# Issuing the stores of the output tiles from GpSimd, behind its sum, in place of SyncE

### What is the reference?

```python
for i in range(DEPTH):                       # DEPTH = 2
    h = rms_norm(x, pre_norm_g[i])
    if i % 2 == 0:
        y = even_mixer(h, ...)               # block-sparse attention and a pooling mixer, then @ w_out
    else:
        y = odd_mixer(h, ...)                # state-space layer and a convolution module, then @ w_out
    x = x + rms_norm(y, post_norm_g[i])

def rms_norm(x, g):
    return x * lax.rsqrt(jnp.mean(x * x, axis=-1) + EPS) * g
```

### Which lines change?

The wait on the sum and the store move from SyncE's program to GpSimd's, right behind the sum. GpSimd's other loads (weights) already go by its own queue. SyncE keeps the load of the next residual tile, which stands behind `outa` in the list and waits for the same semaphore `o_x` (the first `xl` behind tile i waits for `o_x >= i + 1`).

```diff
--- before.py
+++ after.py
@@ SyncE's program
                     elif k == "outa":
                         l, b, tt = it[1:]
                         i = 32 * l + 16 * b + tt
-                        e.wait_ge(o_x, i + 1)
-                        if l == 0:
-                            e.dma_start(out=x1_d[b, tt * 128:(tt + 1) * 128, :], in_=yv[tt % 2]).then_inc(y_st[tt % 2], 16)
-                        else:
-                            e.dma_start(out=phase_rows(out_d, b, tt), in_=yv[tt % 2]).then_inc(y_st[tt % 2], 16)
                         if i == 31:
                             made(e, ("out", 0, 1, 15, 1))
@@ GpSimd's program
                         e.tensor_tensor(out=yv[tt % 2], in0=yv[tt % 2], in1=xb[(32 + i) % 3][:], op=ALU.add).then_inc(o_x, 1)
+                        e.wait_ge(o_x, i + 1)
+                        if l == 0:
+                            e.dma_start(out=x1_d[b, tt * 128:(tt + 1) * 128, :], in_=yv[tt % 2]).then_inc(y_st[tt % 2], 16)
+                        else:
+                            e.dma_start(out=phase_rows(out_d, b, tt), in_=yv[tt % 2]).then_inc(y_st[tt % 2], 16)
```

### What does the profiler show before the change?

The page is one execution under the profiler, slowest core; times in us unless marked ns, Lnnn a source line. Parts: engine busy times, 40 slices in busy tenths (PEclk is TensorE's granted clock), DMA queues, the critical chain, the costliest instruction groups (busy, mean ns, idle before and its releaser), DMA issues.

```text
span 1904.4 us, 26960 instructions; the slowest of 8 cores (1887.3 to 1904.4 us)
## 1 busy us (share of the span) xinstructions
PE 1438.7 (76%) x7672; PEld 667.1 (35%) x7672; DVE 932.8 (49%) x1371; ACT 701.4 (37%) x1158; POOL 646.6 (34%) x622
## 2 busy tenths in 40 slices
PE   1667889868899997666699967667998557884595
PEld 0333433333334333223244423334554224431142
DVE  1643333354425333576546537773444467553653
ACT  2543444355544443333323423331234232322321
POOL 2211333322124223554433225561221243543144
PEclk9887999978999999888799988887999679986598
DMA  8355533762223113743344546769762658855355
GB/s 185 115 136 116 90 67 61 115 146 91 88 56 84 34 36 91 181 158 119 108 101 100 116 118 202 205 185 219 182 166 87 188 158 232 252 170 172 116 171 172
DMA packets 182814, 256.50 MB, mean 135 GB/s; under 512 B 24168, under 2 KB 137576, under 8 KB 181776
## 3 DMA queue, kind: packets, MB, share of 16 engines
q1 hardware_dynamic: 122976, 174.20, 29.6%
q0 software_dynamic: 14128, 34.43, 12.9%
q10 hardware_dynamic: 45568, 46.16, 9.0%
HBM read 203.38 MB, written 82.61 MB: 150 GB/s over the span
## 4 chain that ended last, share of the span: by engine, by line
PE 50%; DVE 15%; issue 12%; DMA 8%; ACT 6%; POOL 5%; ACTq 2%; SPq 1%; DVEq 1%; POOLq 0%
PE pR L1074 12%; PE pR L929 12%; PE pR L1054 4%; PE pXY L1031 3%; PE pS L1003 3%; DVE prep L1575 2%; PE pR L941 2%; DMA buf<-conv 2%; POOL prep L1780 2%; DVE tb L1667 2%; PE pZ L1074 2%; DMA buf<-g 1%; POOL ost L1773 1%; PE pS L1008 1%; DVE pvs L1627 1%
## 5 line engine op out<-in xcount | busy, mean ns | idle before, releaser
L929 PE MATMUL pR<-hT,Wr 128*128 128x512 bf16 x1280 | 322.0, 403 | 20.5 <-DVE t L1459 9.6
L1074 PE MATMUL pR<-hT,buf 128*128 128x512 bf16 x1120 | 262.0, 385 | 3.2 <-DVE hT L1590 3.2
L1368 ACT ACTIVATE PTt<-pS,biasb 128x1024 bf16<-128x1024 f32 (+3 forms) x160 | 157.7, 986 | 160.0 <-PE pS L1008 96.3
L929 PEld LDWEIGHTS pR<-hT,Wr 128*128 128x128 bf16 x1280 | 125.7, 103 | 176.6 <-issue 65.1
L1780 POOL TENSOR_TENSOR prep<-prep,xb 128x1024 f32<-128x1024 f32 x64 | 156.0, 2438 | 51.9 <-DVE prep L1575 27.8
L1054 PE MATMUL pR<-Wr 128*128 128x512 bf16 x448 | 128.9, 440 | 47.2 <-DVE prep L1575 37.4
L1074 PEld LDWEIGHTS pR<-hT,buf 128*128 128x128 bf16 x1120 | 108.9, 99 | 124.5 <-issue 13.2
L1737 POOL TENSOR_TENSOR ul<-ul 128x526 f32<-128x526 f32 (+3 forms) x80 | 88.6, 1108 | 182.5 <-ACT ul L1350 172.8
L1824 POOL TENSOR_TENSOR cws<-wsc,buf 128x512 bf16<-128x512 f32 x64 | 88.6, 1385 | 133.2 <-DVE wsc L1631 130.4
L1388 ACT ACTIVATE prep<-pR 128x512 bf16<-128x512 f32 x94 | 56.0, 596 | 186.6 <-PE pR L1054 178.3
L1223 ACT ACTIVATE tb<-pR 128x512 f32<-128x512 f32 x120 | 71.5, 596 | 127.9 <-PE pR L929 65.0
(11 more groups left out here) (243 smaller groups left out, 2513.4 us busy)
## 6 DMA issues: line engine op xcount, KB each, us to landing
xb<-x SPq DMA_DIRECT2D x96, 512.0 KB, 5.1
x<-prep SPq DMA_DIRECT2D x32, 512.0 KB, 3.7
buf<-cs ACTq DMA_DIRECT2D x128, 128.0 KB, 4.5
out<-prep SPq DMA_DIRECT2D x32, 512.0 KB, 3.6
Wr<-e_w POOLq DMA_DIRECT2D x40, 256.0 KB, 7.9
buf<-o_w POOLq DMA_DIRECT2D x40, 256.0 KB, 5.7
buf<-mat ACTq DMA_DIRECT2D x64, 160.0 KB, 3.9
buf<-conv ACTq DMA_DIRECT2D x64, 160.0 KB, 5.1
```

Of the source, the lines that this page charges most:

```text
L929: ins = e.matmul(rb(it), lhsT=w[:, q, :], rhs=hT[:, q, c * 512:(c + 1) * 512], start=(q == 0), stop=(q == 7))
L1074: ins = e.matmul(rb(it), lhsT=w1[n % 8][:, q, :], rhs=hT[:, q, c * 512:(c + 1) * 512], start=(q == 0), stop=(q == 7))
L1368: e.activation(out=PT[g % 2][:, :, off:512], in_=pS[:, :].rearrange("p (h t) -> p h t", h=2)[:, :, off:512], func=AF.Exp, scale=scale, bia ...
```

### How fast was the old version?

| quantity | value |
|---|---|
| median of 3 runs (lowest to highest) | 1910.43 us (1901.63 to 1910.99) |
| the profiled execution: its own time | 1906.62 us |
| its span, slowest core | 1904.4 us |
| busy: PE, DVE, ACT, POOL | 76%, 49%, 37%, 34% |
| chain that ended last: PE, DVE, issue, DMA, ACT, POOL | 50%, 15%, 12%, 8%, 6%, 5% |
| L1780 POOL sum of a tile, 64 times | 156.0 us busy, 2438 ns each |
| L1773 POOL power, 64 times | 35.2 us busy, 550 ns each |
| 1815 to 1904 us: busy PE, DVE, ACT, POOL | 64.54, 37.59, 22.00, 45.95 us |

### Faster or slower?

The kernel now needs 1.9% more time.

The kernel became slower. It took 1944.25 us (median) against 1909.2 us for the kernel before; the ratio is 1.0187, with a 95% interval of 1.0154 to 1.0221. Some executions, here one of four with 2092.94 us, ran slow with the cores of one die at a lower clock; the medians in this document are over all executions, and the ratios leave such ones out. The profiled execution took 1943.85 us, its span is 1941.6 us on the slowest core (core 1), and the eight spans run from 1923.6 to 1941.6 us (1887.3 to 1904.4 before).

The account below looks back on a forecast made before the run. The prediction took a loop through GpSimd (sum, next power, VectorE's scaling) to pace the last stage. Its terms, 9 + 3 + 1 + 1, came to 14 us of slowdown, giving 1924 us, range 1913 to 1937.

Parts of the forecast that it names:

- In the last stage a loop through GpSimd sets the pace: Last stage: sum, next power without idle time, VectorE's scaling and next sum pace the tiles at 4.71 us each, not TensorE.
- The wait and the issue cost 0.65 us a tile: GpSimd between sum and next power: 0.54 us for an issue, with the wait for its own sum 0.65 us a tile.
- The term for the last stage: Last 16 tiles: 15 x 0.6 = 9 us, since a few have 0.16 us of slack or wait for TensorE.
- that for the batch item before: Batch item before the last stage: six tiles in a row run in the same tight loop, 5 x 0.65 = 3 us.
- The tiles of layer 0 hide the issue, 1 us in all: Layer 0: mostly 1.3 us or more of idle time before the power hides the issue; 1 us for the few others.
- little is waited for the landing: Buffers are written again only some 7 us after their store's issue, so little waiting for landing is expected, but not none.
- The last store lands 1 us later: End of the kernel: issued from GpSimd, the last store may land later than from SyncE, 1 us.
- What SyncE is freed of is off the path: SyncE loses 0.33 us an issue, but the next residual load waits for the same semaphore, so nothing starts earlier.
- The strongest way to no slowdown: Engine hands the issue over while the power already runs; the loop keeps 4.7 us, only the end shifts: 1911 us.

### Why was the prediction wrong?

The direction was right, the size was not: 1924 us with a range of 1913 to 1937 was predicted, 1944.25 us was measured (1909.2 us before).

The main cause of the slowdown: GpSimd's wait for its own sum and the issue of the DMA behind it stand between the sum of a tile and the power of the next, in the loop that paces the last stage, and together they lengthen it from 4.71 to 6.04 us a tile. It is shown by the run in which the stores stayed on SyncE and GpSimd only got the wait and a small copy that nothing needs: it took 1942.84 us beside 1908.15 for the kernel before (ratio 1.0153, against 1.0187 for the change itself), with 6.04 us a tile, and by stretches it holds 30 of the 37.2 us by which the changed kernel grew. Most of the rest, 6.2 us, is one store that landed late.

Point by point:

- *In the last stage a loop through GpSimd sets the pace (sum, power of the next tile, VectorE's scaling, sum).* Right. With the same stores on the same queue moved behind the power, where GpSimd has idle time, the fastest tiles went back to 4.73 us (4.71 before) and the stage to 74.1 us (72.6 before, 90.4 after the change).
- *The wait and the issue cost 0.65 us a tile: 0.54 for the issue, a little for the wait.* This is the step that failed. They cost 1.33 us. Alone, the wait cost 0.24 us a tile (4.95) and an issue 0.60 (5.31), which adds up to 0.84; together they cost 1.33. With the wait ahead of it the issue started 0.5 to 0.7 us behind the sum, and without it at once; why the pair costs that much stays open. The term for the last stage was put at 9 us and measured 17.8, less than 15 x 1.33 since about half of its tiles took 4.9 to 5.2 us before and had slack; that for the batch item before was put at 3 us and measured 6.3.
- The trace of the kernel before held most of the price. There eight weight loads stand behind a wait for GpSimd's own last product of the attention, and the first of them starts 0.55 us behind that product; the eight issues take 4.35 us, 0.54 each. Gap and issue make 1.1 us, an estimate nearer to the 1.33 measured than 0.65. The prediction took only the duration of an issue and left out the idle time ahead of it. That row (timeline of the kernel before, core 3, GpSimd):

```profile
761.30 4.35 POOL L1800 DMA_DIRECT2D buf<-o_w  x8 [0.55 <-POOL ast L1767]
```

- *The tiles of layer 0 hide the issue, 1 us in all, and little is waited for the landing.* Wrong for layer 0: its two batch items grew by 8.9 and 2.3 us. The wait and the small copy, with the stores on SyncE, added 1.9 and 1.7 us there. Of the 8.9, 6.2 come from one store. The very first lands late behind eight weight loads of 256 KB on GpSimd's queue, and VectorE waits 8.9 to 11.5 us for it, against 2.1 to 7.6 before. With that one store back on SyncE the stretch took 155.4 us in place of 161.6. For the last stage it was right: a buffer was scaled again some 7.5 us after its store was issued, the stores landed in 4.7 us, and VectorE waited for none of them. The prediction saw that the 7.0 us landing of GpSimd's loads came from queueing, and then did not ask which store would stand in such a queue.
- *The last store lands 1 us later.* Of about the right size: the output stores landed 1.1 us later. The end took 13.1 us in place of 11.2, so 1.9, as the last store was also issued later, 3.0 us behind the start of its sum in place of 2.4. The Trainium skill (DMA: Bandwidth & Descriptors, "Issuing engine by pattern") gives plain loads and stores to SyncE and calls that path generally faster; the traces agree, with output stores that landed in 4.7 us from GpSimd and in 3.6 us from SyncE.
- *What SyncE is freed of is off the path.* The stretches agree: none got shorter.
- *The strongest way to no slowdown, that GpSimd hands the issue over while the power already runs.* It did not happen: even the issue without a wait delayed the power by its full 0.60 us.

The terms of the prediction came to 14 us, and the stretches and the end grew by 37.2 us: 17.8 against 9 in the last stage, 6.3 against 3 in the batch item before it, 11.2 against 1 in layer 0, 1.9 against 1 at the end. So the price of the wait and issue made 12.1 us of the miss, and layer 0 made 10.2.

### What carries over to other kernels?

Before work is moved onto an engine, find the loops in which that engine stands between two others and read where in its program the work would land. Here the stores right behind the sum made 1944.25 us, and one place further on, behind the power of the next tile, 1922.4 us. Price a DMA issue by the whole distance from the end of the instruction before it to the start of the one behind it, in a place of the old trace where it stands behind the same kind of wait, and not by its duration. And ask for each transfer that changes queues what already stands in the new one: one store behind eight weight loads lengthened its stretch by 6.2 us.

### What did the runs show of the hardware?

On GpSimd a wait for its own last instruction and a DMA issue cost more together than apart. The four cases in the last stage, from the end of the sum to the start of the power: -0.04 us with neither, 0.20 with the wait, 0.54 with the issue (1883.70 - 1883.16), 1.24 with the wait and the small copy (1883.31 - 1882.07). The part that only the pair shows, some 0.5 us, lies ahead of the issue. A wait that is satisfied already does not bring it: with the stores moved behind the power of the next tile, the issue started 0.13 us after that power. Why it is there was not tried further; the traces show it as idle time of GpSimd and nothing inside it. The Trainium skill (Perfetto Trace Analysis, "GPSIMD Engine Instruction") advises to time GpSimd by the spacing of starts and not by reported durations; this case agrees, since the issue's 0.59 us explain less than half of the 1.33 us that the starts moved apart.
